# Turning the normalised prompt rows with transposing DMAs and scaling them in place on VectorE

**Profiler page.** How to read it: one execution, slowest core, us unless ns; L and a number is a source line. 1 busy time by engine, 2 the same in 40 slices (tenths; PEclk the granted TensorE clock), 3 DMA queues, 4 the chain that set the end, 5 groups by cost and what they waited for, 6 DMA issues and landing times.

```text
span 656.0 us, 13288 instructions; the slowest of 8 cores (649.2 to 656.0 us)
## 1 busy us (share of the span) xinstructions
PE 581.0 (89%) x4239; PEld 357.8 (55%) x4239; DVE 314.4 (48%) x699; ACT 303.0 (46%) x652; POOL 38.3 (6%) x83
## 2 busy tenths in 40 slices
PE   2355798888797999979999999999999999999995
PEld 1332454555344544545666666666666666667762
DVE  4617756567366797763532532252253235225331
ACT  3425979754457347643442343344234333424331
POOL 8100100000100001020100000000000000000000
PEclk9957999797797988979999999999999999999999
DMA  8999963578694044979999100010010001001001
GB/s 186 168 162 235 175 155 56 99 114 141 121 199 155 1 86 141 164 119 160 166 171 173 65 2 1 1 66 1 1 66 1 1 1 65 1 1 65 1 1 65
DMA packets 14612, 58.34 MB, mean 89 GB/s; under 512 B 3141, under 2 KB 4409, under 8 KB 10450
## 3 DMA queue, kind: packets, MB, share of 16 engines
q0 software_dynamic: 9072, 48.32, 39.3%
q1 hardware_dynamic: 5474, 9.16, 4.4%
HBM read 86.25 MB, written 6.96 MB: 142 GB/s over the span
## 4 chain that ended last, share of the span: by engine, by line
PE 70%; DMA 10%; issue 6%; DVE 6%; ACT 5%; POOL 1%; DVEq 0%; ACTq 0%; POOLq 0%
PE ps L800 25%; PE ps L814 21%; DMA w_lat_bf<-w_lat 5%; PE ps L773 5%; PE ps L827 4%; DMA xfP<-xp 4%; PE ps L669 2%; PE ps L580 2%; PE ps L720 2%; DMA wmB<-w_mod 2%; PE ps L677 1%; PE ps L536 1%; ACT PT L979 1%; PE ps L506 1%; PE ps L782 1%
## 5 line engine op out<-in xcount | busy, mean ns | idle before, releaser
L800 PE MATMUL ps<-h2T,w 128*128 128x256 bf16 x1536 | 197.6, 275 | 3.5 <-DVE h2T L1488 2.1
L800 PEld LDWEIGHTS ps<-h2T,w 128*128 128x128 bf16 x1536 | 150.2, 98 | 59.3 <-issue 6.1
L814 PE MATMUL ps<-w,hid 128*128 128x512 bf16 x640 | 160.4, 379 | 0.0
L1043 ACT ACTIVATE rl<-ps 128x256 f32<-128x256 f32 x192 | 73.3, 384 | 183.1 <-PE ps L800 173.1
L1502 DVE TENSOR_TENSOR hid<-rl 128x256 bf16<-128x256 f32 x166 | 69.7, 423 | 152.5 <-ACT rl L1043 147.4
L814 PEld LDWEIGHTS ps<-w,hid 128*128 128x128 bf16 x640 | 61.0, 98 | 47.0 <-issue 0.6
L979 ACT ACTIVATE PT<-ps 128x1024 bf16<-128x1024 f32 x56 | 56.0, 1021 | 18.6 <-PE ps L720 10.3
L773 PE MATMUL ps<-w_o_bf,catT 128*128 128x512 bf16 x192 | 49.0, 402 | 0.9 <-issue 0.5
L1051 ACT ACTIVATE junk<-ps 128x512 bf16<-128x512 f32 x24 | 14.4, 602 | 36.8 <-PE ps L814 23.6
L773 PEld LDWEIGHTS ps<-w_o_bf,catT 128*128 128x128 bf16 x192 | 19.1, 102 | 21.8 <-issue 5.8
L1463 DVE TENSOR_TENSOR otmp<-ps,G_a 128x512 f32<-128x512 f32 x24 | 16.6, 690 | 27.5 <-ACT junk L988 27.4
(11 more groups left out here) (284 smaller groups left out, 701.8 us busy)
## 6 DMA issues: line engine op xcount, KB each, us to landing
w<-w_ff POOLq DMA_DIRECT2D x16, 1024.0 KB, 19.8
wmB<-w_mod POOLq DMA_DIRECT2D x8, 1024.0 KB, 10.4
wmA<-w_mod POOLq DMA_DIRECT2D x4, 1024.0 KB, 19.6
xfP<-xp POOLq DMA_DIRECT2D x8, 512.0 KB, 18.0
xfS<-xs POOLq DMA_DIRECT2D x4, 512.0 KB, 8.4
xfO<-xs POOLq DMA_DIRECT2D x4, 512.0 KB, 40.2
w_o_bf<-w_o POOLq DMA_DIRECT2D x1, 2048.0 KB, 17.9
x<-xs POOLq DMA_DIRECT2D x4, 512.0 KB, 6.4
```

The lines of the kernel that those rows point to most:

```text
L800: mm = pe.matmul(b.ap[:, 0:256], w1[fc // 4][:, kc, (fc % 4) * 128:(fc % 4 + 1) * 128], h2T[sg % 2][:, kc, :], start=kc == 0, stop=kc == 7)
L814: mm = pe.matmul(b.ap, hid[r][:, i * 128:(i + 1) * 128], w2[fc // 4][:, fc % 4, half * 512:(half + 1) * 512], start=fc == 0, stop=fc == 31)
L1043: act.activation(out=rl[fc % 2][:, :], in_=b.ap[:, 0:256], func=AF.Relu).then_inc(b.out_act.mark(("f1", sg, fc)))
```

**Old kernel.**

| what | value |
|---|---|
| time before, median of 3 | 658.16 us (656.53 to 658.4) |
| profiled execution, its own time | 657.06 us |
| its span on the slowest core (core 1) | 656.0 us |
| TensorE, VectorE, ScalarE busy | 581.0, 314.4, 303.0 us |
| 120 to 150 us: TensorE busy, granted clock, DMA share | 24.73 of 30 us, 0.82, 0.74 |
| 180 to 210 us: the same | 23.87 of 30 us, 0.89, 0.78 |
| 330 to 656 us: the same | 318.0 of 326 us, 1.00, 0.15 |
| `hT` of P0 and P1: ScalarE evictions x8, median | 774 ns |
| `hT` of P0 and P1: VectorE evictions x8, median | 542 ns |
| `G_a` from DRAM, 256 KB each, on SyncE's queue, issue to landing, median | 4.6 us |

**Task.**

```python
h = _rms(x, p['g_attn_pre']) * (1.0 + scale_a) + shift_a
proj = h @ p['w_in']          # q_lora | kv_lora | k_rope | u | v
...
q = (_rms(cq, p['g_q']) @ p['w_uq'])...
attn = _attend(q, k, val)
sgu = _sgu(u, v, ...)
mix = jnp.concatenate([attn, sgu], axis=-1) @ p['w_o']
x = x + gate_a * _rms(mix, p['g_attn_post'])
h = _rms(x, p['g_ffn_pre']) * (1.0 + scale_f) + shift_f
f = jnp.square(jax.nn.relu(h @ p['w_ff1'])) @ p['w_ff2']
x = x + gate_f * _rms(f, p['g_ffn_post'])
```

**Change tried.** For P0 and P1 (not for S and O) the units `h` become units `ht`. SyncE issues four transposing DMAs for each group, each from 128 rows of `xnb` (128x1024 bf16, 256 KB) into `hT`, when those rows are written and the readers of the old `hT` are done. VectorE then applies scale and shift in place in `hT`, eight instructions of 128x512, the first of them waiting for the fourth transfer. TensorE and ScalarE have no part in it; `lat` and `v` wait for VectorE's eighth instruction. In SyncE's program P0's transfers stand behind the `G_a` gates (units 4 and 5), and P1's behind the `G_f` gates. The order of the units around them is changed a little.

```diff
@@ -67,15 +67,15 @@
     "v.S.2 s.S.4.0 pv.S.3.2 s.S.4.1 K.S.3.512 park.3 vs.S.0 u.S.0 v.S.3 u.S.1 s.S.4.2 u.S.2 u.S.3 pv.S.4.0 vs.S.1 vs.S.2 lT.O vs.S.3 s.S.5.0 pv.S.4.1",
     "pv.S.4.2 s.S.5.1 V.S.6 kr.O vr.S vn.S.0 park.4 s.S.5.2 V.S.7 vn.S.1 vn.S.2 pv.S.5.0 K.S.3.768 vn.S.3 s.S.6.0 pv.S.5.1 V.S.8 sq.P0.0 s.S.6.1",
     "sq.P0.1 pv.S.5.2 park.5 sq.P0.2 sq.P0.3 s.S.6.2 xr.P0 m.5.0 pv.S.6.0 s.S.6.3 xn.P0.0 xn.P0.1 sgu.S.0 sgu.S.1 pv.S.6.1 xn.P0.2 s.S.6.4 pv.S.6.2",
-    "xn.P0.3 pv.S.6.3 V.S.9 s.S.7.0 pv.S.6.4 sgu.S.2 s.S.7.1 den.S.6 h.P0.0 pv.S.7.0 m.6.0 h.P0.1 h.P0.2 pv.S.7.1 h.P0.3 h.P0.4 s.S.7.2 h.P0.5 h.P0.6",
-    "s.S.7.3 h.P0.7 m.6.1 pv.S.7.2 s.S.7.4 K.S.0.768 lat.P0.0 m.7.0 pv.S.7.3 lat.P0.1 s.S.0.3 s.S.0.4 m.7.1 lat.P0.2 lat.P0.3 pv.S.7.4 s.S.1.3 K.S.1.768",
+    "xn.P0.3 pv.S.6.3 V.S.9 s.S.7.0 pv.S.6.4 sgu.S.2 s.S.7.1 den.S.6 pv.S.7.0 m.6.0 ht.P0.0 ht.P0.1 pv.S.7.1 ht.P0.2 ht.P0.3 s.S.7.2 ht.P0.4 ht.P0.5",
+    "s.S.7.3 m.6.1 ht.P0.6 ht.P0.7 pv.S.7.2 s.S.7.4 K.S.0.768 lat.P0.0 m.7.0 pv.S.7.3 lat.P0.1 s.S.0.3 s.S.0.4 m.7.1 lat.P0.2 lat.P0.3 pv.S.7.4 s.S.1.3 K.S.1.768",
     "ms.P0 lr.P0 pv.S.0.3 s.S.1.4 den.S.7 m.8.0 den.S.0 pv.S.0.4 pv.S.1.3 m.8.1 ln.P0 pv.S.1.4 sgu.S.3 cT.P0.0 cT.P0.1 s.S.2.3 s.S.2.4 m.9.0 aT.S.3 q.P0.1",
     "K.S.2.768 q.P0.3 den.S.1 s.S.3.3 m.9.1 pv.S.2.3 s.S.3.4 pv.S.2.4 den.S.2 pv.S.3.3 den.S.3 lT.P0 pv.S.3.4 m.10.0 q.P0.0 s.S.4.3 q.P0.6 q.P0.2",
     "s.S.4.4 aT.S.1 pv.S.4.3 V.P0.0 m.11.0 V.P0.1 pv.S.4.4 q.P0.7 V.P0.2 s.S.5.3 s.S.5.4 den.S.4 v.P0.0 v.P0.1 V.P0.3 K.P0.1.0 vs.P0.0 pv.S.5.3",
     "v.P0.2 K.P0.3.0 pv.S.5.4 aT.S.0 v.P0.3 vs.P0.1 den.S.5 vs.P0.2 u.P0.0 vs.P0.3 aT.S.2 K.P0.2.0 u.P0.1 u.P0.2 u.P0.3 vr.P0 vn.P0.0 vn.P0.1 vn.P0.2",
     "sq.P1.0 q.P0.5 q.P0.4 sq.P1.1 vn.P0.3 o.S.0.0 kr.P0 sq.P1.2 sq.P1.3 K.P0.0.0 xr.P1 o.S.0.1 s.P0.0.0 s.P0.1.0 xn.P1.0 xn.P1.1 xn.P1.2 xn.P1.3 o.S.1.0",
-    "h.P1.0 pv.P0.0.0 h.P1.1 or.S.0 den.P0.0 h.P1.2 fin.S.0 h.P1.3 s.P0.2.0 h.P1.4 o.S.1.1 s.P0.3.0 h.P1.5 or.S.1 pv.P0.1.0 sgu.P0.0 den.P0.1 o.S.2.0",
-    "pv.P0.2.0 den.P0.2 s.P0.4.0 h.P1.6 o.S.2.1 pv.P0.3.0 h.P1.7 fin.S.1 s.P0.5.0 den.P0.3 o.S.3.0 aT.P0.0 lat.P1.0 fin.S.2 aT.P0.1 or.S.2 pv.P0.4.0",
+    "pv.P0.0.0 or.S.0 den.P0.0 fin.S.0 s.P0.2.0 ht.P1.0 o.S.1.1 ht.P1.1 s.P0.3.0 ht.P1.2 or.S.1 ht.P1.3 pv.P0.1.0 ht.P1.4 sgu.P0.0 den.P0.1 o.S.2.0 ht.P1.5",
+    "pv.P0.2.0 den.P0.2 s.P0.4.0 ht.P1.6 o.S.2.1 ht.P1.7 pv.P0.3.0 fin.S.1 s.P0.5.0 den.P0.3 o.S.3.0 aT.P0.0 lat.P1.0 fin.S.2 aT.P0.1 or.S.2 pv.P0.4.0",
     "pv.P0.5.0 o.S.3.1 den.P0.4 den.P0.5 lat.P1.1 lat.P1.2 aT.P0.2 lat.P1.3 s.P0.6.0 sgu.P0.1 ms.P1 sgu.P0.2 s.P0.7.0 pv.P0.6.0 den.P0.6 sgu.P0.3 pv.P0.7.0",
     "fin.S.3 lr.P1 ln.P1 or.S.3 v.P1.0 den.P0.7 v.P1.1 cT.P1.0 vs.P1.0 cT.P1.1 v.P1.2 lT.P1 vs.P1.1 u.P1.0 aT.P0.3 q.P1.0 q.P1.5 V.P1.0 vs.P1.2 V.P1.1",
     "v.P1.3 q.P1.1 vs.P1.3 K.P1.1.0 q.P1.4 K.P1.0.0 kr.P1 q.P1.3 u.P1.1 vr.P1 vn.P1.0 u.P1.2 q.P1.2 vn.P1.1 V.P1.2 u.P1.3 q.P1.7 vn.P1.2 V.P1.3 vn.P1.3",
@@ -325,6 +325,8 @@
     ones_pool = sig("ones_pool")
     prep_act = sig("prep_act")
     hid_dve = sig("hid_dve")
+    hT_in = sig("hT_in")
+    h_dve = sig("h_dve")
     tail_act = sig("tail_act")
     tail_dve = sig("tail_dve")
 
@@ -559,17 +561,15 @@
             b = h_bank(g, kc)
             if kc == 0:
                 pe.wait_ge(*xnb_dve.at((g, 3)))
-                if g == "P0":
-                    assert ("u", "S", 3) in issued and ("lat", "S", 3) in issued
-                if g == "P1":
-                    assert ("u", "P0", 3) in issued and ("lat", "P0", 3) in issued
             claim(b, ("h", g, kc))
             for t in range(4):
                 mm = pe.transpose(b.ap.bitcast(BF16)[:, t * 128:(t + 1) * 128], XNB[g][:, t, kc * 128:(kc + 1) * 128], ident_bf[:, :])
             mm.then_inc(b.full.mark(("h", g, kc)))
 
         def latent(g, t):
-            if t == 0:
+            if t == 0 and g != "O":
+                pe.wait_ge(*h_dve.at((g, 7)))
+            if t == 0 and g == "O":
                 for kc in range(8):
                     pe.wait_ge(*(h_bank(g, kc).out_dve if kc % 2 else h_bank(g, kc).out_act).at(("h", g, kc)))
             lo = 256 if g == "O" else 0
@@ -664,7 +664,7 @@
             claim(b, ("v", g, i))
             pe.wait_ge(*w_v_in.at("w"))
             if g != "S":
-                pe.wait_ge(*h_bank(g, 7).out_dve.at(("h", g, 7)))
+                pe.wait_ge(*h_dve.at((g, 7)))
             for kc in range(8):
                 mm = pe.matmul(b.ap[:, 0:512], HT[g][:, kc, i * 128:(i + 1) * 128], w_v_bf[:, kc, :], start=kc == 0, stop=kc == 7)
             mm.then_inc(b.full.mark(("v", g, i)))
@@ -1220,6 +1220,12 @@
                 dve.tensor_scalar(out=HT[g][:, kc, :], in0=b.ap.bitcast(BF16)[:, 0:512], scalar1=modA[:, 0, kc, c:c + 1], scalar2=modB[:, 0, kc, c:c + 1],
                                   op0=ALU.mult, op1=ALU.add).then_inc(b.out_dve.mark(("h", g, kc)))
 
+        def scaled_h(g, kc):
+            if kc == 0:
+                dve.wait_ge(*hT_in.at((g, 3)))
+            dve.tensor_scalar(out=HT[g][:, kc, :], in0=HT[g][:, kc, :], scalar1=modA[:, 0, kc, 0:1], scalar2=modB[:, 0, kc, 0:1], op0=ALU.mult, op1=ALU.add).then_inc(
+                h_dve.mark((g, kc)))
+
         def first_lat():
             rk = stat[:, 16:24].rearrange("p (t k) -> p t k", k=2)
 
@@ -1489,7 +1495,7 @@
                                   op0=ALU.mult, op1=ALU.add).then_inc(b.out_dve.mark(("h2", 0, kc)))
 
         first_lat()
-        do_units({"xn": x_norm, "ctx": context, "m": modulation, "h": normal_h, "lat": latent, "ms": mean_squares, "ln": lat_norm, "lT": turn_latents, "cT": turn_queries,
+        do_units({"xn": x_norm, "ctx": context, "m": modulation, "h": normal_h, "ht": scaled_h, "lat": latent, "ms": mean_squares, "ln": lat_norm, "lT": turn_latents, "cT": turn_queries,
                   "kr": spread_keys, "q": query, "qr": rotated_cos, "qs": rotated_sin, "rq": rotated, "K": keys, "V": values, "vs": value_stats, "vn": value_norm, "sgu": sgu,
                   "park": parked, "den": divided, "aT": turn_heads, "o": out_proj, "fin": finish, "pst": lambda: prep_stats(0), "h2": first_prep_tr})
 
@@ -1711,6 +1717,16 @@
             sp.dma_start(out=nckv[r, :].rearrange("(t p) d -> p t d", p=128), in_=ckvn_f[:, :, :]).then_inc(nckv_out.mark(g, 16), 16)
             sp.dma_start(out=nkr[r, :].rearrange("(t p) d -> p t d", p=128), in_=lat[:, :, 384:416]).then_inc(nkr_out.mark(g, 16), 16)
 
+        def turned_h(g):
+            p = full_before(g)
+            for i in range(4):
+                if i == 0:
+                    sp.wait_ge(*bank("u.%s.3" % p).full.at(("u", p, 3)))
+                    sp.wait_ge(*bank("v.%s.3" % p).full.at(("v", p, 3)))
+                    sp.wait_ge(*lat_bank(p, 3).full.at(("lat", p, 3)))
+                sp.wait_ge(*xnb_dve.at((g, i)))
+                sp.dma_start_transpose(out=HT[g][:, :, i * 128:(i + 1) * 128], in_=XNB[g][:, i, :]).then_inc(hT_in.mark((g, i), 16), 16)
+
         sp.dma_start(out=rows_s[0:16, :], in_=cond).then_inc(cond_in.mark("c", 16), 16)
         sp.dma_start(out=rows[0:98, :], in_=grow).then_inc(rows_in.mark("g", 16), 16)
         sp.dma_start(out=mt[:], in_=meta.partition_broadcast(128)).then_inc(mt_in.mark("m", 16), 16)
@@ -1720,6 +1736,7 @@
         for j in (4, 5):
             sp.wait_ge(*lat_dve.at(("O", "krb")))
             gate_spread_dma(j)
+        turned_h("P0")
         for j in (10, 11):
             sp.wait_ge(*gate_in[j - 6].at((j - 6, 1)))
             gate_rows_dma(j)
@@ -1727,6 +1744,7 @@
         for j in (10, 11):
             sp.wait_ge(*lat_bank("O", 3).full.at(("lat", "O", 3)))
             gate_spread_dma(j)
+        turned_h("P1")
         latents_out("P1")
         for sg in range(6):
             for i in range(1 if sg == 5 else 2):
```

**Effect.** Slower: a run takes 1.8% more time than it did.

| | before | after |
|---|---|---|
| median of 5 runs | 658.4 us (656.53 to 659.28) | 668.86 us (666.93 to 675.32) |
| ratio to before, 95% interval | | 1.0182 [1.0142, 1.0222] |
| profiled execution, median span of its 8 cores | 652.4 us | 664.65 us |
| `lat.P0` starts, median of the 8 cores | 134.1 us | 145.9 us |
| `lat.P1` starts, median of the 8 cores | 218.3 us | 230.3 us |

The change makes the kernel 10.5 us slower. A few executions of these kernels, in which the cores of one die run at a lower granted clock and the time is 4 to 11% longer, are left out of every time and ratio. The profiled execution after took 675.32 us, the longest of the five: its slowest core (core 0, 674.3 us) is an extreme, and the other seven took 655.9 to 666.7 us. So core 0 shows the effect enlarged, and core 1 (662.3 us) shows it as most cores have it.

The account below looks back on a forecast made before the run. Ahead of 330 us, TensorE's order and VectorE's evictions were taken to bind where P0 is turned, then transfers: modulation weights and P1's rows. Sum: 658.2 + 5 (P0's delay) - 2 (P1's transposes), about 661 us; range 652 to 671.

Parts of the forecast that it names:

- the sign: Whole kernel: slower, about 661 us; chances 0.57 slower by over 0.3%, 0.13 within 0.3%, 0.30 faster by over 0.3%.
- `lat.P0` would start 5 us late: P0's first projection: starts at about 139.5 us instead of 134.6, after transfers landing at about 137 us; plus 5 us.
- The transfers start when SyncE is through with the gates, and need 6 to 10 us: P0's four transfers: wait for SyncE until 128.0 us, take 6 to 10 us together, land at about 137 us.
- Scaling in 2 us: VectorE's eight instructions after P0's transfers: estimated 0.25 us for one and 2 us for all.
- The delay passes on to the end nearly in full: From `lat.P0` onward: the plus 5 us is passed on to P1's rows nearly in full, feed-forward part unchanged.
- P1's rows: After the last modulation weights: the chain's next transfers, landing at about 196 us, moved by a TensorE delay at 135 us.
- P1 gives 2 us back: P1: transfers fit ahead of the projection at 220 us; of 3.28 us of transposes about 2 us come back.
- The other side, quick transfers and a faster kernel at 654.5 us: P0's four transfers take only some 3 us, `lat.P0` starts no later, both groups give time back; 0.30 for faster.

**Why the prediction had the sign and missed the size.**

The forecast was slower, 661 us (range 652 to 671); measured were 668.86 us against 658.4 us. The sign held, and so did the way, a delay of P0 handed on to the end. The size of that delay did not, because what made most of it, a large load among the transfers, was not in the sum: plus 10.5 us instead of plus 3. That the time still lies inside the range is owed to the width of the range.

**The main cause.** GpSimd issued the 1 MB load of the next modulation weights (m.8) while SyncE was still issuing P0's four transposing transfers (1 MB together), ahead of the fourth on all eight cores, and `lat.P0`, the first projection of P0, and VectorE wait for the fourth. With the load beside them they took a median of 16.5 us from first issue to the point where VectorE could scale; with the load held back until they had landed they took 8.9 us, and the kernel fell from 668.9 to 663.5 us (ratio to before 1.0182 [1.0142, 1.0222] and 1.0062 [1.0044, 1.0081]). With the transfers issued ahead of the gate transfers as well (two of 256 KB that SyncE had issued first), it took 657.15 us, ratio 0.9973 [0.9949, 0.9998]. The two causes are thus the overlap, some 6 to 8 us (1.2% by the ratios, 10.5 less 4.1 us by the times), and the late issue, some 6 us (plus 0.62% turned into minus 0.27%); together they outweigh the loss, and the change without them is slightly faster than before. The split holds for this order of the two repairs; the early issue alone was not run. And a 2 MB load put beside P1's transfers, which otherwise need 7.8 to 8.5 us, stretched them to 16.5 to 20.4 us. The same four transfers added to the kernel before, with nothing of the projections waiting for them, moved the median core by only 1.3 us, where the change moved it by 7.8 us: it is the wait for the stretched transfers that costs on most cores, not their traffic.

Step by step:

- *`lat.P0` would start 5 us late.* This term failed: 11.8 us on the median core (134.1 to 145.9). It was built on four transfers landing at about 137 us, 6 to 10 us together, from the landing time of plain transfers, and took no load beside them into account. I had seen that a delay of TensorE moves these loads, and not that a TensorE freed of 4.27 us of transposes brings one of them forward: it was issued at 130.1 to 132.4 us on the eight cores (132.8 to 135.2 us before), ahead of the fourth transfer. With the load in its old place, in the run with the transfers added to the kernel before, the fourth landed 8.3 to 12.9 us after the first issue on seven cores, and 45 us after it on the eighth.
- *The transfers start when SyncE is through with the gates, and need 6 to 10 us.* Right for transfers by themselves: 7.7 to 10.5 us in P0 with the load held, 7.8 to 8.5 us in P1 alone; 5.3 to 8.6 us of it is SyncE's issuing of the four. SyncE was free at 124.4 to 128.5 us, depending on the core, not always at 128.0.
- *Scaling in 2 us.* One instruction took 406 ns, not 250, and the eight with their gaps 2.75 us. A small miss, as is the first `lat.P0` at 2.93 us instead of 1.57 us: TensorE's granted clock was 0.50 in it (1.2 GHz), after the wait, and 1.00 (2.4 GHz) before the change.
- *The delay passes on to the end nearly in full.* Right in the profiled executions: plus 11.8 us at `lat.P0`, plus 12.0 us at `lat.P1`, plus 12.25 us at the end of the median core (652.4 to 664.65). The profiled execution after is the longest of five, though: over all five the median core moved by 7.8 us, so some of the delay may be made up in others. With the load held, 4.7 us at `lat.P0` and 4.1 us in the kernel. The way goes over the modulation loads, each issued when TensorE is through with an earlier unit; the last of them stands in the chain of waits of all eight cores, before and after. P1's rows, which were named as the next step, were indeed called in 12.6 us later, but they stand in the chain of three cores before and of five after; on the others, the slowest one after among them, the chain goes on over TensorE's projections.
- *P1 gives 2 us back.* Nearly: with P1 alone turned by DMA the kernel gained 0.22% (0.06% to 0.38%), about 1.4 us.
- *The other side, quick transfers and a faster kernel at 654.5 us.* Not in this form. The transfers took 7.7 us or more even by themselves, not 3. The run with early transfers and the load held came out on the faster side, by 0.27%.

**The slowest core.** The time is that of the slowest of eight. With the same transfers added aside to the kernel before, with nothing of the projections waiting for them, the median core was at 652.0 to 656.0 us, but one or two cores per run were at 660 to 673 us and the kernel at 669.13 us, ratio 1.0157 [1.009, 1.0223]. On one such core the fourth transfer took 38.0 us to land and the modulation load behind it held the chain for 33 us; it was the only core of that run on which the 1 MB load was issued ahead of the fourth transfer. The sum had no such term. In the changed kernel it hardly enters the median time: the median core of its five executions was at 661.45 to 664.65 us (before: 652.15 to 655.25 us), which is 7.8 us more by the medians, and only the longest execution has a core far above the others (674.3 us, the next at 666.7 us). Why one core and not the others crawls stays open.

**Queues beside each other.** On a core after the change the stretch from 127 to 156 us held 4,583 packets, 4,270 of them under 512 B, for 3.00 MB: SyncE's queue had 4,357 of them for 1.26 MB, GpSimd's 224 for 1.70 MB. The transfers are many small packets beside a load of few large ones. The Trainium skill, DMA: Bandwidth & Descriptors, section Queues, rings and completion order, says that each DMA engine takes turns between its queues and changes only at packet boundaries. The trace agrees so far as both streams run at the same time and the small-packet one is stretched about twofold (16.5 us against 8.9 us), while the load of m.8 landed in 8.8 to 11.5 us on seven cores (9.1 to 10.4 us before); that the turns are the reason isn't shown by any run here.

**Transposing by itself.** Alone, P1's 1 MB was ready for VectorE within 7.8 to 8.5 us of its first issue, and a 1 MB load of `w_mod` landed in 9.1 to 10.4 us. The Trainium skill, Advanced Engine Details and Errata, section X-Bar Transpose (TRN2), has transposing DMAs as fast as regular ones. The runs agree where no load goes beside them, as far as a transfer inside the core's memory can be compared with a load from DRAM; P0's 16.5 us is what it came to in a stretch with a load.

**What to carry to other kernels.**

Before work moves from an engine to the DMA engines, list the loads that will be in flight then, with the order as it will be, since an engine that gets faster calls in its loads earlier (here by 2.7 us on the median core, which put the load ahead of the fourth transfer). A transfer on which an in-order engine waits should be issued the moment its source is written, and a large load that nobody waits for yet can be held behind it: here this turned plus 1.8% into minus 0.3%. And look at the spans of all cores: a stream that is nearly harmless on seven cost some 19 us on the eighth in one execution.

**What was not expected of the hardware.**

- A transposing transfer of 128x1024 bf16 occupied SyncE's queue for 1.22 to 1.39 us in P1 after the change, for up to 4.48 us in P0 with the load of m.8 held, and for up to 13.96 us when that load ran beside it; the two plain 256 KB gate transfers took 0.99 to 1.9 us together.
- Four of them beside a 1 MB load let VectorE scale 15.5 to 26.8 us after the first issue, against 7.8 to 8.5 us for P1's when they went alone. The load itself landed in 8.8 to 11.5 us on seven cores (9.1 to 10.4 us before) and in 22.5 us on the worst.
- On single cores both streams together crawled: 38.0 us for one transfer of 256 KB, while the other seven cores of that execution ended at 648.5 to 656.8 us.
